# First norm's weights turned alone, HGRN keys in two parts, a state update moved up, and twenty products of the ones matrix at the start

### Which function is being tuned?

```python
def rms_norm(x, w):
    y = x * lax.rsqrt(jnp.mean(x * x, axis=-1, keepdims=True) + RMS_EPS)
    return y * w

def swiglu(h, w_gu, w_down):
    gate, up = jnp.split(h @ w_gu, 2, axis=-1)
    return (jax.nn.silu(gate) * up) @ w_down

def step(S, inp):                        # the recurrence, chunk by chunk
    qc, kc, vc, gc = inp
    b = jnp.cumsum(gc, axis=1)
    ...
    k_dec = kc * jnp.exp(b_last[:, None] - b)
    S_new = S * jnp.exp(b_last)[..., None] + jnp.einsum('bshk,bshv->bhkv', k_dec, vc)
    return S_new, o_intra + o_inter

for li in range(2):
    h = h + 0.5 * swiglu(rms_norm(h, ffn1_norm[li]), ffn1_w_gu[li], ffn1_w_down[li])
    h = h + mixer(rms_norm(h, mix_norm[li]))      # GLA or HGRN2, with its output projection
    h = h + 0.5 * swiglu(rms_norm(h, ffn2_norm[li]), ffn2_w_gu[li], ffn2_w_down[li])
    gate = jax.nn.sigmoid(rms_norm(h, ple_norm[li]) @ ple_w_gate[li])
    h = h + gate * (p[li] @ ple_w_proj[li])
y = rms_norm(h, final_norm)
```

### What was edited?

- The first transfer (weights of the first norm, 16 rows) has a semaphore of its own, and those 16 rows are turned and copied alone behind tile 0. The other 79 rows follow behind the first weight unit (`vectors`). SyncE no longer waits for the small vectors before it starts the weights' transfers.
- ScalarE loads its table of functions before the first wait.
- TensorE multiplies the ones matrix with itself twenty times, into a bank not otherwise used then, before it waits for the prompt.
- In HGRN groups the decay of the keys (`EX` and `K`) is made in two parts, the first two heads' prompt and then the rest; TensorE turns the first eight chunks after part one.
- In the output projection the parts 1 and 2 of the sample states' update stand ahead of `tile_low` on VectorE.

```diff
@@ sync
-                    sp.wait_ge(s["kdec_made"], gr.gi + 1)
+                    sp.wait_ge(s["kdec_made"], N_KD[gr.gi + 1])
...
         token_loads()
-        sp.wait_ge(s["const_dma"], 16 * N_VEC_LOADS)
@@ key_parts
+    def key_parts(gr):
+
+        return [(0, gr.NH * T)] if gr.NH == 2 else [(0, 2 * T_PROMPT), (2 * T_PROMPT, gr.NH * T)]
@@ tensor
+        def vectors():
+
+            pe.wait_ge(s["const_dma"], 16 * (N_VEC_LOADS - 1))
+            pe.wait_ge(s["h_done"], 8)
+            pe.transpose(ps[:, 7, 0:VROWS], ROWS, ident[0:VROWS, 0:VROWS]).then_inc(s["vec_turned"], 1)
...
+                    if e == 0 and f == 0 and up == 0:
+                        vectors()
+                    if e == 0 and f == 1 and up == 0:
+                        pe.wait_ge(s["vec_made"], 2)
...
-            pe.wait_ge(s["kdec_made"], gi + 1)
+            pe.wait_ge(s["kdec_made"], N_KD[gi] + 1)
             pe.wait_ge(s["lvl_out"], LEVELS * gi + 6)
             keys(0)
...
                 if NH == 4 and j == 2:
                     pe.wait_ge(s["kd_out"], N_KD[gi] + 1)
+                    pe.wait_ge(s["kdec_made"], N_KD[gi + 1])
                     keys(1)
...
+        pe.wait_ge(s["dve_const"], 1)
+        for i in range(20):
+            pe.matmul(ps[:, 5, 0:P], ones[:, :], ones[:, :], start=True, stop=True)
         pe.wait_ge(s["ident_made"], 2)
-        pe.wait_ge(s["dve_const"], 1)
         pe.wait_ge(s["x_in"], 16)
...
-                pe.wait_ge(s["const_dma"], 16 * N_VEC_LOADS)
-                pe.transpose(ps[:, 7, 0:VROWS], ROWS, ident[0:VROWS, 0:VROWS]).then_inc(s["vec_turned"], 1)
+                pe.wait_ge(s["norm_in"], 16)
+                pe.transpose(ps[:, 7, 0:NORM_ROWS], ROWS[0:NORM_ROWS], ident[0:NORM_ROWS, 0:NORM_ROWS]).then_inc(s["vec_turned"], 1)
@@ scalar
                 token_sums()
+                act.wait_ge(s["vec_made"], 2)
                 up_out(0)
...
-            act.wait_ge(s["ksuf_made"], 2 * gi + 2)
-            act.activation(EX[:, 0:NH * T], EX[:, 0:NH * T], ACT.Exp, scale=gs).then_inc(s["ksuf_exp"], 1)
+            for part, (c0, c1) in enumerate(key_parts(gr)):
+                act.wait_ge(s["ksuf_made"], 2 * gi + (2 if c1 == NH * T else 1))
+                act.activation(EX[:, c0:c1], EX[:, c0:c1], ACT.Exp, scale=gs).then_inc(s["ksuf_exp"], 1)
...
-            act.dma_start(ROWS[rows:rows + k, :], src).then_inc(s["const_dma"], 16)
+            act.dma_start(ROWS[rows:rows + k, :], src).then_inc(s["const_dma" if rows else "norm_in"], 16)
             rows += k
+        act.preload_act_table_set("natural_log_exp_and_others")
         act.wait_ge(s["pool_const"], 1)
@@ vector
-            dve.wait_ge(s["ksuf_exp"], gi + 1)
-            dve.tensor_tensor(K[:, 0:NH * T], K[:, 0:NH * T], EX[:, 0:NH * T], ALU.mult).then_inc(s["kdec_made"], 1)
-            dve.wait_ge(s["kdec_made"], gi + 1)
+            for part, (c0, c1) in enumerate(key_parts(gr)):
+                dve.wait_ge(s["ksuf_exp"], N_KD[gi] + part + 1)
+                dve.tensor_tensor(K[:, c0:c1], K[:, c0:c1], EX[:, c0:c1], ALU.mult).then_inc(s["kdec_made"], 1)
+            dve.wait_ge(s["kdec_made"], N_KD[gi + 1])
...
-                tile_low(e, m)
                 if m in (1, 2):
                     sequences(last, m)
+                tile_low(e, m)
...
         dve.wait_ge(s["vec_turned"], 1)
-        dve.tensor_copy(vecs[:, :], ps[:, 7, 0:VROWS]).then_inc(s["vec_made"], 1)
+        dve.tensor_copy(vecs[:, 0:NORM_ROWS], ps[:, 7, 0:NORM_ROWS]).then_inc(s["vec_made"], 1)
...
-        dve.wait_ge(s["vec_made"], 1)
+        dve.wait_ge(s["vec_turned"], 2)
+        dve.tensor_copy(vecs[:, NORM_ROWS:VROWS], ps[:, 7, NORM_ROWS:VROWS]).then_inc(s["vec_made"], 1)
+        dve.wait_ge(s["vec_made"], 2)
         dve.tensor_tensor(lbd[:, 0, :], lbr[:, 0, :], lbr[:, 1, :], ALU.subtract).then_inc(s["lb_a"], 1)
```

More of the change, by code:

```diff
@@ L44 @@
 VROWS = ROW_LB + 2 * KT_D
+NORM_ROWS = 2 * KT_D
 N_VEC_LOADS = 9
@@ L257, in _build @@
     names = (
-        "raw0 raw1 raw2 raw3 hi_made lo_made mm_units pc masks_made tail_zero const_dma x_in x_in0 x_in1 x_in2 x_in3 w_gkup_in p_in s0_in out_y "
+        "raw0 raw1 raw2 raw3 hi_made lo_made mm_units pc masks_made tail_zero const_dma norm_in x_in x_in0 x_in1 x_in2 x_in3 w_gkup_in p_in s0_in out_y "
         "out_state dve_const pool_const ident_made x_turned h_done uh_done sq_done u_done ssq_added norm_mm "
```

### What does the profiler show before the change?

One profiled execution on the slowest core, in us unless ns is written; L12 is line 12 of the kernel. 1 busy time (PEld: TensorE's weight loads), 2 busy tenths in 40 slices (PEclk: granted clock), 3 DMA queues, 4 the chain that ended last, 5 costly groups with the idle time before them and its releaser, 6 DMA issues. The chain is left out here.

```text
span 2259.8 us, 41792 instructions
## 1 busy us (share of the span) xinstructions
PE 2235.4 (99%) x17529; PEld 2185.0 (97%) x17529; DVE 1576.0 (70%) x2133; ACT 1092.7 (48%) x1579; POOL 395.2 (17%) x271
## 2 busy tenths in 40 slices
PE   8999999999999999999999999999999999999998
PEld 8999999988899999999999999998999999999998
DVE  7888833647578888635788884359678688886344
ACT  7555623343545555423655562265465555555234
POOL 3222101102121221000222210005022212220001
PEclk9999999999999999999999999999999999999999
DMA  4333422324242333333233333322332333333231
GB/s 134 103 104 94 114 86 83 88 72 126 66 134 77 95 111 101 89 102 87 65 112 94 105 98 100 92 75 57 95 116 76 99 94 94 101 106 104 84 99 45
DMA packets 387337, 213.34 MB, mean 94 GB/s; under 512 B 7007, under 2 KB 381438, under 8 KB 387150
## 3 DMA queue, kind: packets, MB, share of 16 engines
q1 hardware_dynamic: 386928, 210.59, 32.9%
q10 hardware_dynamic: 190, 0.05, 0.0%
q0 software_dynamic: 32, 0.03, 0.0%
HBM read 198.98 MB, written 11.67 MB: 93 GB/s over the span
## 5 line engine op out<-in xcount | busy, mean ns | idle before, releaser
L621 PE MATMUL ps<-u_diffs,w_high 128*128 128x272 f32 x2560 | 486.9, 287 | 2.3 <-DVE w_low L1731 1.7
L621 PEld LDWEIGHTS ps<-u_diffs,w_high 128*128 128x128 f32 x2560 | 401.7, 188 | 3.0 <-issue 3.0
L621 PE MATMUL ps<-u_diffs,w_low 128*128 128x272 f32 x1280 | 368.7, 288 | 0.0
L1635 DVE TENSOR_TENSOR w_low<-w_raw,w_high 128x1024 fp32r<-128x1024 f32 x205 | 262.9, 1300 | 91.2 <-ACT w_high L1094 90.9
L2311 POOL TENSOR_TENSOR hidden<-t_gate,t_up 128x544 f32<-128x544 f32 x84 | 191.8, 2283 | 716.6 <-ACT t_gate L1216 716.6
L560 PE MATMUL ps<-hid_high,w_high 128*128 128x272 f32 x1408 | 290.4, 287 | 0.0
L560 PE MATMUL ps<-hid_high,w_low 128*128 128x272 f32 x1408 | 289.5, 288 | 0.0
L560 PE MATMUL ps<-hid_low,w_high 128*128 128x272 f32 x1408 | 289.2, 287 | 0.0
L621 PE MATMUL ps<-u_high,w_low 128*128 128x272 f32 x960 | 278.4, 290 | 0.0
L621 PE MATMUL ps<-u_high,w_high 128*128 128x272 f32 x960 | 275.6, 287 | 0.2 <-DVE w_low L1731 0.2
L621 PE MATMUL ps<-u_low,w_high 128*128 128x272 f32 x960 | 275.7, 287 | 0.0
(11 more groups left out here) (275 smaller groups left out, 4209.2 us busy)
## 6 DMA issues: line engine op xcount, KB each, us to landing
w_raw<-in_ffn_w_gu_dram SPq DMA_DIRECT2D x176, 512.0 KB, 5.1
w_raw<-in_ffn_w_down_dram SPq DMA_DIRECT2D x64, 512.0 KB, 4.2
w_raw<-in_hgrn_w_in_dram SPq DMA_DIRECT2D x32, 512.0 KB, 4.2
w_raw<-in_gla_w_in_dram SPq DMA_DIRECT2D x25, 512.0 KB, 4.3
w_raw<-in_ffn_w_down_dram SPq DMA_DIRECT2D x32, 384.0 KB, 4.1
w_raw<-in_ple_w_gate_dram SPq DMA_DIRECT2D x16, 512.0 KB, 4.3
states_s<-in_state_gla_dram SPq DMA_DIRECT2D x8, 512.0 KB, 5.5
out_gla_s_dram<-states_s SPq DMA_DIRECT2D x8, 512.0 KB, 3.5
```

The costliest lines, as they stand in the source:

```text
L621: mm = pe.matmul(ps[:, bank, 0:HALF], half_slot(w, base, h)[:, k * P:(k + 1) * P], x(k), start=start and k == 0 and part == 0, stop=k == K ...
L1635: dve.tensor_tensor(WL[:, slot, :], RAW[:, slot, :], WH[:, slot, :].bitcast(F32), ALU.subtract)\
```

### What were the times without the change?

| | us |
|---|---|
| median of 3 runs (2258.69 to 2264.6) | 2263.31 |
| the profiled execution: its own time | 2261.69 |
| the profiled execution: span of the trace | 2259.8 |
| TensorE (PE) busy | 2235.4 (99%) |
| VectorE (DVE) busy | 1576.0 (70%) |
| ScalarE (ACT) busy | 1092.7 (48%) |
| GpSimd (POOL) busy | 395.2 (17%) |
| TensorE waits for the first part of the prompt | 5.3 |
| TensorE waits for the last small vectors (L1031) | 2.7 |
| two mirror turns (L975) that begin at 10.18 us | 0.64 |
| two mirror turns (L975) that begin at 15.06 us | 0.39 |
| first matmul of the first weight unit begins at | 18.87 |

### What was expected?

The prediction took TensorE, busy for 99% of the span, to bound the kernel; 3.0 (start) + 1.2 (keys) + 1.1 (sample states) = 5.3 us takes 2263.31 to 2258.0 us, range 2254.5 to 2261.5 us.

### Faster or slower?

The edit hardly moved the run time (-0.25%).

| | before | changed |
|---|---|---|
| median of 13 runs each, us | 2261.86 (2258.69 to 2264.74) | 2256.46 (2254.07 to 2258.45) |
| ratio, 95% interval | | 0.9975 (0.9968 to 0.9982) |
| span of the profiled execution, us | 2259.8 | 2254.7 |
| mean granted clock of TensorE in it | 0.996 | 0.996 |

The kernel is faster by 5.4 us; the interval of the ratio corresponds to 4.1 to 7.2 us of 2261.86. The two profiled executions lie 5.1 us apart.

What follows compares the result with a forecast made beforehand.

Steps and rivals of the forecast that it cites:

- The start: Up to the first norm's last u_low: u_high begins 4.4 us earlier, of which 3.0 count, bounds 1.4 and 4.8.
- the 3.0: At the start: us counted of the 4.4 us, as ScalarE stalls for the first weight unit, landing near 11 to 12.5 us.
- The twenty products: At the start, on idle TensorE: delay nothing noticeable and let two mirror turns take 0.39 instead of 0.64 us.
- the keys: In the two HGRN groups: TensorE waits 0.6 us each for decayed keys; half come over 1 us sooner, so 1.2 us go.
- the state update: TensorE's wait for the sample states, 1.1 us, goes, as tile_low and its wait for u_high no longer stand ahead.
- The sum: Whole kernel: 3.0 + 1.2 + 1.1 = 5.3 us, taking 2263.31 to 2258.0 us.
- The way to a slower kernel: Between the first products: TensorE idles and falls to its slower rate, some 8 us lost, 2270 us; slower by over 0.3%: 0.04.

### Why the kernel became faster, and where the prediction was right and wrong

The changed kernel took 2256.46 us against 2261.86 before, 5.4 less, ratio 0.9975 (0.9968 to 0.9982); forecast were 5.3 us less and 2258.0, counted from a first median of 2263.31. The cause is two gains on TensorE's path, which was 99% busy before and after. The first is at the start. The weights' transfers no longer wait for nine small loads, and ScalarE's work ahead of the first weight unit begins sooner; the unit is split into its high and low part at 12.17 us instead of 13.85, worth 1.65 us to the end. The second is that TensorE's waits in the mixer of layer 1 (0.6 us twice for the decayed keys, now made in two parts, and 1.1 for the sample states, now updated ahead of other work on VectorE) are gone, worth 2.48 us in the trace. With the start alone changed the kernel took 2259.57 us (ratio 0.9989, 0.9980 to 0.9997), with the mixers' parts alone 2256.99 (0.9983, 0.9974 to 0.9992); the two shortfalls from 1, 0.0011 and 0.0017, add up to 0.0028, which fits 0.0025.

**The start.** The forecast was that the early turn of the first norm's weights and the early table would bring ScalarE's first u_high 4.4 us forward, to 7.4 us, that the first unit would land at 11 to 12.5 us and hold it, and that 3.0 us would be left, within 1.4 to 4.8. The mechanism held: ScalarE waited 1.01 us for the unit. The sizes did not. The first u_high came at 9.12 us, 2.7 forward and not 4.4, as TensorE was still at the twenty products when the prompt arrived. Of the gain 1.65 us were left, and the 3.0 is the term that was mis-sized. It could have been taken from the forecast's own landing: the split stood at 13.85, and 11 to 12.5 us is 1.4 to 2.9 before that. Nothing behind the first split got faster: from the split to the last u_low it was 9.08 us before and 9.09 after, and within 9.06 to 9.16 in all eight kernels.

The split waits for two things, the landing of the unit and ScalarE's own work ahead of it. Before, they ended together, at 13.83 and 13.85 us; in the changed kernel at 12.18 and 11.16. With the transfers put back behind the small loads, and all else kept, the split came at 13.69 and the lead was 0.28 us, so without the earlier landing there is no gain. With the first unit put between the prompt's second and third quarters it landed by 8.5 us, the split came at 11.14, right behind ScalarE's work, and the lead was 2.85. That the transfers alone would also have given nothing is read from the trace of the kernel before, where ScalarE had no gap from 10.55 to 13.85 us; no run shows it. The unit was issued 6.35 us sooner (3.38 instead of 9.73) but landed only 1.7 sooner, behind 2.1 MB of prompt: 8.8 us from issue to landing instead of 4.1. The Trainium skill's page "DMA: Bandwidth & Descriptors", section "Queues, rings and completion order", says that each DMA engine consumes a ring's descriptors in ring order; the trace agrees, as the unit issued at 2.27, ahead of half of the prompt, landed after 6.2 us.

**The table.** It loads in 1.28 us, now at 4.76 us under the wait for the prompt. The page "ScalarE: Activation LUTs" of the Trainium skill, section "What ACT_TABLE_LOAD costs", gives about 1.283 us for the load; the trace agrees. Before, it stood in ScalarE's work ahead of the split, so its move is part of what let the split come sooner; with the transfers late it gave nothing.

**The twenty products.** The forecast was that they delay nothing noticeable and let the turns run at the faster rate. The second half held: a mirror turn (one product of a prompt tile, two instructions in the trace, which the forecast counted as two turns) took 0.39 us from 7.29 us on, where before it took 0.64 at 10.18. The first half missed: the twenty are 40 matrix instructions in the trace, took 6.21 us in all and ended at 7.34, so the prompt's first tile, there since 5.25, was turned from 7.18 on. In the changed kernel both cost and benefit end in the wait for the weight unit. That cover is thin: with the start alone changed the products took 6.90 us, and the split came at 11.89 with no wait left; with the first unit early the split stood behind ScalarE's work and so behind them. Without the products the lead was 2.39 us and the split began at 11.59, and the kernel took 2255.07 us (ratio 0.9969, 0.9959 to 0.9980), so nothing was lost by leaving them out. Whether they had any part in when the unit landed can't be told from one trace of each kernel. The Trainium skill's page "TensorE: Matmul & The Clock Gate", section "Part 1: The HAM clock gate", says that the default state is throttled and that activity releases it. The rates agree: without the products the turns kept the slower rate until 12.4 us (0.63 us for a mirror turn), with them they had the faster one from the first turn. The profile's granted clock does not record it; it reads 1.00 up to 17.3 us in both.

**The mixers.** The forecast was 1.2 us for the keys and 1.1 for the state update, and that both would be kept. The sum of 2.3 measured 2.48 in the changed kernel and 2.42 with these parts alone. Read from the additions to the residual stream on either side, the state update is worth 1.2 us in every kernel that has it. The keys are worth 1.25 us in the changed kernel (the lead goes from 3.3 to 4.6 us between 1469 and 1771 us) and 1.35 with the mixers' parts alone, but only 0.6 with the first unit early and 0.4 with the weights late. In these two TensorE reaches the products of queries and states sooner and waits there, 0.5 and 0.7 us in all. The wait of 0.4 us ahead of the last group's level products, in four executions, stands in the changed kernel too and took nothing away there. What both waits are for the profile does not name.

**The sum.** 3.0 + 1.2 + 1.1 came close to 5.4, but not by its terms, and that is luck: the traces bear out 1.65 + 2.48 = 4.1 us, the lower edge of the measured 4.1 to 7.2. In the profiled pair the rest was the clock: a stretch at the lower level near 499 us stood in the kernel before and not in the changed one and was worth 1.66 us, while 0.2 us was lost elsewhere in layer 0, and the lower level at the end took 0.5 back. The forecast did not have this term. It is not shown to belong to the change: the stretch near 499 us stood in all six other kernels, early start or not, and one near 1605 us was missing in the kernel without the twenty products only. The last 16 us scatter as well: from the last residual addition to the end of the span, four of the six other kernels gained 0.9 to 1.4 us on the kernel before, one 0.7, and one lost 0.2. What stays open is about 1 us of the median difference, which may be the scatter of such stretches (single executions of one kernel lie 3 to 7 us apart) or a small effect that one trace for each kernel can't show.

**The way to a slower kernel** was that TensorE, ahead of the others, idles and falls to its slower rate. In the changed kernel it waited 0.38 and 0.70 us and kept its rate. With the weights late it waited 1.9 us and did fall to the slower rate, where pairs of products took 0.65 instead of 0.41 us (granted clock 0.55 at 17.3 to 21.0 us). No loss is left of it further on: the lead was 0.28 us, about what the split, 0.16 us earlier than before, would give by itself.

### What carries over to other kernels?

Where several chains meet at one instruction, a head start counts only up to the chain that arrives last, and the chains have to be compared before the change as well as after it. Here the landing and ScalarE's work both ended near 13.85 us before and at 12.18 and 11.16 after, so the split moved by 1.68 us and the kernel's lead was 1.65, though the first u_high moved by 2.7. Issuing a transfer earlier on a queue that is already full moves its landing by less, 1.7 us for 6.35 of issue here, so the order in the queue is worth as much as the time. Filler products should end before the data can arrive, and their length be read in instructions of the trace, not in calls.

### What did the runs show of the hardware?

- A product of two 128x128 float32 matrices stands in the trace as two matrix instructions, and twenty of them took 6.11 to 6.90 us in four traces (6.21 in the changed kernel, 0.31 us each on the mean).
- TensorE had short stretches at the lower of its two clock levels inside work in which it was busy throughout (8.00 of 8.00 us busy, mean granted clock 0.79), near 499 us in seven of eight kernels and near 1605 us, 9.8 to 10.0 of 10.0 us busy and mean 0.83, in seven of eight as well. Each was worth up to 1.7 us, as much as the whole gain at the start. Executions of the changed kernel sort by their mean granted clock: 2258.2 us on the mean at 0.995, 2254.07 at 0.999. That mean also counts the end of the kernel, where the lower level costs little.
- The first unit's landing scattered by 0.6 us between kernels that issued it at the same 3.38 us (splits at 11.59, 11.89 and 12.17).
